# Two transformer blocks on one core: who clears the semaphores between programs, where the list's scatter is waited for, and the order of the states' inputs

## The chip, the cores and the metric

One core of a Trainium2 chip runs the whole kernel in one launch. The time is device microseconds; the shown one is the median of three runs. Five engines have instruction streams of their own: TensorE (PE; its weight loads are listed as PEld), VectorE (DVE), ScalarE (ACT), GpSimd (POOL) and SyncE (SP), which issues most DMAs.
## The reference, cut to what matters

```python
def reference(x, ...):                      # x: 1 x 2048 x 1024
    x = first_block(...)                    # retention and pooling, then 32 experts (top 4), then a gated projection, norm
    return second_block(x, ...)             # latent attention beside a state space model, output projection

# first block, experts
logits = hn @ router_w + router_b
top_vals, top_idx = lax.top_k(logits, 4)    # each token goes to 4 of 32 experts
...
# second block
z = rms_norm(x) @ w_in                      # columns: q 256, kv 128, k_rope 64, g_attn 512, u_ssm 512, g_ssm 512
attn = mla_attention(z_q, z_kv, z_kr, positions, ...)      # 4 heads, 2048 x 2048 scores
ssm = s5_bidirectional(u_ssm, lam, log_dt, b, c, d_skip)   # 32 groups of 16 channels, 64 complex states, both directions
```

The state space part is computed by chunks of T = 8 steps: tables A1 (powers times b) bring a chunk's inputs into a state, tables G (powers times c) bring a state to the outputs, and "lags" holds the response of outputs to inputs at distances of -7 to 7 steps inside a chunk; the skip weight d is added at distance 0.

## The kernel before, in words

The kernel is a row of seven programs (functions named ..._phase), each a block of five instruction streams with semaphores of its own: mixer, experts, combine, states, attention, outputs, output. At a block's end every engine drains and all meet at a barrier. Then, for all but the last program, `clear_semaphores` (line 64) opens a block in which SP alone resets the finished program's semaphores (the next program gets the same numbers) while the other four go to the second barrier. A semaphore allocated through `S["keep"]` lives on and is not cleared. The lists of names (lines 223, 997, 1614, 2076, 2408 and 2863, with a few more in the first three and the last) give 76, 38, 37, 30, 44 and 14 semaphores.

**Mixer, the end.** For each of 16 tiles of 128 tokens DVE works out the places of the tile's tokens in the experts' lists (`pos_cur`, `tok_cur`, lines 605 and 606), and POOL scatters the tokens' numbers there with four indirect DMAs (line 398), 64 in all. After the loop POOL waits until all have landed (line 405). The last tile's scatter is among the last things in the program.

**Experts, the beginning.** POOL makes an identity (line 98), reads table entries into registers (line 1013), loads the first 128 token numbers of the first expert's list (`ids`, line 1084) and gathers their rows (line 1090). SP waits for those numbers (`ids_in`, 32) before its first load of weights; from there on it streams 25 pieces an expert, 800 in all, into a ring of five stages (line 1056), ACT makes the high half (line 1129) and DVE the low half (line 1260) of each, and PE multiplies.

**States.** SP loads lam and log_dt, then b, u (two DMAs, columns of z from DRAM, into the place of X), c (8 DMAs) and d_skip. DVE works out powers and b_bar, A1 for direction 0 and then 1, then eight parts of G. ACT copies C out of PSUM after PE's 16 transposes; then it rearranges a half of u by groups (`u_perm`, line 2180, in region_a, whose second half A1 of direction 1 fills later), copies 8 banks of PE's transposes into U, and does the same for the second half of u, once the first half's transposes are done. DVE waits for all 16 groups of transposes (`u_ps`, line 2270) before A1 of direction 1. PE transposes A1 (line 2321), forms the states (line 2329), ACT copies them to X (line 2192), and PE multiplies b_bar and G to the lags (line 2343), which ACT copies (lines 2198 to 2201) and POOL completes: skip times identity, plus two sums (lines 2153 to 2157). SP stores U, then, when G is complete, G (4.6 MB), then loads attention's first inputs into the place of A1T (two weights, two gains, positions, two column blocks of z), which may begin when the states are copied (`s_act`), then stores the lags, and waits for all three stores.

**Attention, the beginning.** SP loads z's q columns and copies the lags to the table `toep`. DVE scales w_uq and w_ukv by the gains (lines 2604, 2606) before PE may transpose them. POOL makes the identity, zeroes half of `qr_bf` (line 2518) and writes 32 frequencies (line 2521), from which DVE forms the angles (line 2609 on), ACT the sines (2533, 2534), and DVE the rotated keys. ACT's squares of z_q and z_c (lines 2538, 2539), a pair per tile, stand behind the sines; DVE waits for all of them (`sumsq`, line 2632), scales z's rows, and PE transposes them.

Of the kernel before, what the change touches and what calls it, by code (L numbers as in the profile page):

```python
# [63 lines left out]
def clear_semaphores(nc, s):  # L64
    with nc.Block() as block:
        @block.sync
        def _(sp):
            for signal in s.values():
                sp.sem_clear(signal)

# [47 lines left out]
def mixer_phase(nc, I, S):  # L118
# [3 lines left out]
    with ExitStack() as ctx:  # L122
# [86 lines left out]
        pos_cur = sb("pos_cur", [P, TOPK], I32)  # L209
        tok_cur = sb("tok_cur", [P, 1], I32)  # L210
# [23 lines left out]
        s.update({n: S["keep"].enter_context(nc.semaphore(n)) for n in ('scattered',)})  # L234
# [135 lines left out]
        def _(pool):  # L370
# [34 lines left out]
            pool.wait_ge(s["scattered"], 16 * TOPK * TILES)  # L405

# [671 lines left out]

# [898 lines left out]
T = 8  # L1977
# [49 lines left out]
def states_phase(nc, I, S):  # L2027
# [3 lines left out]
    with ExitStack() as ctx:  # L2031
# [26 lines left out]
        u_perm = region_a[:, T * SSM_W:2 * T * SSM_W].rearrange("p (g s h) -> p g s h", g=GS, s=T)  # L2058
# [17 lines left out]
        names = """params b_in c_in u_in skip_in ident_ready raw_ps raw_sb ang_ready sines c_ps C_ready u_ps  # L2076
# [34 lines left out]
        def _(sp):  # L2111
            for n, name in enumerate(("s5_lam_re_2", "s5_lam_im_2")):
                sp.dma_start(raw[:, n, :], I[name][0].rearrange("d (q g) p -> (d q) (g p)", g=2)).then_inc(s["params"], 16)
            sp.dma_start(logdt[:, :], I["s5_log_dt_2"][0].rearrange("d (q g) -> (d q) g", g=2)).then_inc(s["params"], 16)
            for r, name in enumerate(("s5_b_re_2", "s5_b_im_2")):
# [3 lines left out]
            u_t = S["z"].rearrange("(a c s) d -> a c s d", a=CT, s=T)  # L2119
            for a in range(CT):  # L2120
                sp.dma_start(u_rows[:, a, :, :], u_t[a, :, :, Z_U:Z_GS]).then_inc(s["u_in"], 16)
# [9 lines left out]
            sp.wait_ge(s["G_ready"], 2)  # L2131
            sp.dma_start(S["g_aside"], G[:, :, :, :]).then_inc(s["put_aside"], 16)
# [14 lines left out]
        def _(pool):  # L2147
# [3 lines left out]
            pool.wait_ge(s["skip_in"], 16)  # L2151
            pool.wait_ge(s["w_sb"], 16)
            ch.link(pool.tensor_tensor(skip_m, ident[0:GC, 0:GC].unsqueeze(1).to_broadcast([GC, GS, GC]),
                                       skip[:, :].unsqueeze(2).to_broadcast([GC, GS, GC]), ALU.mult))
            middle = lags[:, :, (T - 1) * GC:T * GC]
            ch.link(pool.tensor_tensor(middle, middle, lag0, ALU.add))
            pool.tensor_tensor(middle, middle, skip_m, ALU.add).then_inc(s["lags_ready"], 1)

        @block.scalar
        def _(act):  # L2160
# [4 lines left out]
            act.activation(cos, ang, ACT.Sin, scale=0.5).then_inc(s["sines"], 1)  # L2165
            for n in range(4):
# [7 lines left out]
            for n in range(16):  # L2174
                a, b = n // 8, n % 8
                if b == 0:
                    act.wait_ge(s["u_in"], 16 * CT)
                    if a > 0:
                        act.wait_ge(s["u_ps"], n)
                    act.activation(u_perm, u_rows[:, a, :, :].rearrange("p s (g h) -> p g s h", h=GC),  # L2180
                                   ACT.Copy).then_inc(s["u_by_group"], 1)
                act.wait_ge(s["u_ps"], n + 1)
                act.activation(U[:, 4 * b:4 * b + 4, a * P:(a + 1) * P],
                               PS[5 + n % 3][:, :].rearrange("p (g c) -> p g c", g=4), ACT.Copy).then_inc(s["u_sb"], 1)
# [19 lines left out]
        def _(dve):  # L2204
# [87 lines left out]
        def _(pe):  # L2292
# [11 lines left out]
            for n in range(16):  # L2304
                a, b = n // 8, n % 8
                if n > 2:
                    pe.wait_ge(s["u_sb"], n - 2)
# [1100 lines left out]
```

## Time and profile before

| | |
|---|---|
| median of three runs | 5543.3 us (5541.6 to 5545.59) |
| the profiled execution's own time | 5537.53 us |
| its span, first to last instruction | 5535.9 us |
| busy: PE / DVE / ACT / POOL | 94% / 58% / 39% / 11% |

The six changes of program cut the span into stages. Busy us of PE, DVE and ACT, the mean TensorE clock granted (1.00 is full speed) and the DMA engines' busy share in each:

| stage | us | PE | DVE | ACT | clock | DMA |
|---|---|---|---|---|---|---|
| 0 to 950, mixer | 950 | 882.7 | 462.7 | 236.7 | 0.98 | 0.75 |
| 950 to 3528, experts | 2578 | 2510.5 | 1850.0 | 1254.6 | 0.99 | 0.64 |
| 3528 to 4231, combine | 703 | 653.9 | 279.9 | 186.7 | 0.97 | 0.32 |
| 4231 to 4364, states | 133 | 66.7 | 81.5 | 67.8 | 0.76 | 0.47 |
| 4364 to 5128, attention | 764 | 725.1 | 333.5 | 273.3 | 0.97 | 0.04 |
| 5128 to 5227, outputs | 99 | 84.0 | 13.6 | 12.3 | 0.92 | 0.45 |
| 5227 to 5536, output | 309 | 255.7 | 199.9 | 145.0 | 0.91 | 0.38 |

The page counts waiting, branching, clearing and DMA-issuing instructions as idle; they are found by their source line. In a timeline a bracket holds the idle time of the engine before an instruction and what ended it. The landing of a DMA is counted from the start of its issue.

### The profile page before, as it was taken

Reading aid. Unit: us, or ns where it says so; the run is one execution under the profiler, and the core shown is the slowest. Engines: PE = TensorE matmul, PEld = TensorE weight load, DVE = VectorE, ACT = ScalarE, POOL = GpSimd, SP = SyncE. Lnnn points to the kernel's source line nnn. Section 1 sums busy time; section 2 is a strip of 40 time slices with the busy share of each in tenths; the row PEclk is TensorE's granted clock in tenths of the full one; section 3 lists DMA queues with packets and bytes.
Section 4 is the critical chain, followed back from the end, with each engine's and each line's share of the span. In section 5 each row is a group of like instructions: output and inputs, shape, how many; then the busy total and the mean of one; then the engine's idle time right before and its main releaser. Section 6 shows DMA issues by size and latency. Waiting matters only on the chain. (4 is left out here: it accounts for less than half of the span.)

```text
span 5535.9 us, 78003 instructions
## 1 busy us (share of the span) xinstructions
PE 5178.5 (94%) x25453; PEld 3527.3 (64%) x25454; DVE 3221.1 (58%) x6021; ACT 2176.3 (39%) x3294; POOL 633.3 (11%) x865
## 2 busy tenths in 40 slices
PE   7999996899999999999999999799996599999698
PEld 4666664566666666666666666455554488888365
DVE  5444444667676777777777777644343544444166
ACT  4222221444444445555555555222223533333154
POOL 0000000000000000000000000101000299300000
PEclk9999997899999999999999999899998799999899
DMA  8777774656556567777777776522322300000533
GB/s 287 232 258 227 251 238 144 218 163 191 179 173 196 161 201 235 235 235 235 235 235 235 235 235 216 176 99 102 110 98 87 105 5 9 7 7 7 181 113 104
DMA packets 432864, 921.87 MB, mean 167 GB/s; under 512 B 62960, under 2 KB 87984, under 8 KB 432048
## 3 DMA queue, kind: packets, MB, share of 16 engines
q1 hardware_dynamic: 372208, 758.67, 42.2%
q10 hardware_dynamic: 33216, 87.05, 4.9%
q0 software_dynamic: 27280, 74.02, 4.1%
q8 instruction: 101, 1.65, 0.1%
q14 instruction: 59, 0.48, 0.0%
HBM read 774.11 MB, written 147.59 MB: 166 GB/s over the span
## 5 line engine op out<-in xcount | busy, mean ns | idle before, releaser
L1260 DVE TENSOR_TENSOR w_lo_gate<-stage,w_hi 128x1024 bf16<-128x1024 f32 (+1 forms) x800 | 929.8, 1179 | 188.1 <-ACT w_hi L1129 131.0
L1129 ACT ACTIVATE w_hi<-stage 128x1024 fp32r<-128x1024 f32 (+1 forms) x800 | 791.5, 1017 | 577.9 <-PE GU L950 297.9
L947 PE MATMUL GU<-w_hi,x_hl 128*128 128x512 f32 x2048 | 859.2, 420 | 17.7 <-DVE x_hl L1265 7.6
L948 PE MATMUL GU<-w_hi,x_hl 128*128 128x512 f32 x2048 | 810.8, 396 | 0.0
L950 PE MATMUL GU<-w_lo_gate,x_bf 128*128 128x512 bf16 x2048 | 499.4, 382 | 0.0
L947 PEld LDWEIGHTS GU<-w_hi,x_hl 128*128 128x128 f32 x2048 | 386.0, 188 | 133.6 <-issue 27.4
L947 PE MATMUL Y<-w_hi,a_hl 128*128 128x512 f32 x1024 | 456.7, 446 | 1.7 <-DVE a_hl L1271 1.7
L948 PEld LDWEIGHTS GU<-w_hi,x_hl 128*128 128x128 f32 x2048 | 387.0, 189 | 82.7
L948 PE MATMUL Y<-w_hi,a_hl 128*128 128x512 f32 x1024 | 404.4, 395 | 0.0
L950 PEld LDWEIGHTS GU<-w_lo_gate,x_bf 128*128 128x128 bf16 x2048 | 174.9, 98 | 255.4 <-issue 89.9
L2672 DVE TENSOR_REDUCE ntop<-SC 128x1 f32<-128x2048 f32 x64 | 146.7, 2292 | 269.8 <-PE SC L2781 269.8
L1135 ACT ACTIVATE acted<-pre 128x256 f32<-128x256 f32 (+1 forms) x304 | 131.7, 433 | 412.5 <-DVE pre L1288 392.2
L950 PE MATMUL Y<-w_lo_gate,a_bf 128*128 128x512 bf16 x1024 | 287.8, 383 | 0.0
L1090 POOL DMA_INDIRECT rows<-hn,ids x77 | 78.8, 1024 | 1779.5 <-PE TX L1480 1744.1
L2806 PE MATMUL O<-shared 128*128 128x128 f32 x2048 | 265.0, 275 | 0.2 <-ACT shared L2579 0.2
L1284 DVE TENSOR_TENSOR pre<-GU,b_gu 128x512 f32<-128x512 f32 x256 | 175.8, 687 | 132.3 <-PE GU L950 131.6
L2806 PEld LDWEIGHTS O<-shared 128*128 128x128 f32 x2048 | 246.2, 191 | 1.8 <-ACT shared L2579 0.5
L789 PE MATMUL TR<-mixer_stage,c_all 128*128 128x512 f32 x512 | 231.1, 603 | 9.9 <-DMA mixer_stage<-w_out_rows 9.3
L947 PEld LDWEIGHTS Y<-w_hi,a_hl 128*128 128x128 f32 x1024 | 193.2, 189 | 53.1 <-DVE a_hl L1271 2.1
L1913 PE MATMUL G<-w_lo_gate,hT 128*128 128x512 f32 x512 | 225.2, 598 | 0.7 <-ACT hT L1704 0.7
L947 PE MATMUL Z<-w_in_hi,x_hi 128*128 128x512 f32 (+1 forms) x512 | 212.7, 415 | 3.2 <-ACT x_bf L1716 2.3
L948 PEld LDWEIGHTS Y<-w_hi,a_hl 128*128 128x128 f32 x1024 | 193.8, 189 | 33.8
(613 smaller groups left out, 9274.3 us busy)
## 6 DMA issues: line engine op xcount, KB each, us to landing
stage<-in_expert_w_gate_up_dram SPq DMA_DIRECT2D x512, 512.0 KB, 5.1
stage<-in_expert_w_down_dram SPq DMA_DIRECT2D x224, 512.0 KB, 6.2
mixer_stage<-w_in_lo SPq DMA_DIRECT2D x150, 512.0 KB
mixer_stage<-in_w_out_dram SPq DMA_DIRECT2D x65, 512.0 KB, 9.3
expert_rows<-zero_y SPq DMA_DIRECT2D x64, 512.0 KB
mixer_stage<-w_out_rows SPq DMA_DIRECT2D x64, 512.0 KB
b_gu<-in_expert_b_gate_up_dram ACTq DMA_DIRECT2D x128, 256.0 KB, 4.7
expert_rows<-acted ACTq DMA_DIRECT2D x64, 512.0 KB, 3.0
```

Source lines behind the costliest of these rows:

```text
L789: mm = pe.matmul(out, catT[:, k, :], rows[:, q, :], start=(part == 0 and pair == 0 and q == 0), stop=(part == 1 and pair == 1 and q == 1))
L947: pe.matmul(out, high(k), w_high(k), start=(k == first), stop=False)
L948: pe.matmul(out, low(k), w_high(k), start=False, stop=False)
L950: mm = pe.matmul(out, short(k), w_low(k), start=False, stop=(k == last))
L1090: pool.indirect_dma_start(rows[:, :], None, S["hn"], bass.IndirectOffsetOnAxis(ap=ids[:, :], axis=0)).then_inc(s["rows_in"], 16)
L1129: act.activation(w_hi[:, c, ks, :], staged, ACT.Copy).then_inc(s["hi_done"], 1)
L1135: act.activation(act_of(c)[0:n], gate[0:n], ACT.Tanh, scale=ALPHA / 2).then_inc(s["tanh_ready"], 1)
L1260: dve.tensor_tensor(w_lo[:, c, ks, :], staged, w_hi[:, c, ks, :], ALU.subtract).then_inc(s["lo_done"], 1)
L1284: ch.link(dve.tensor_tensor(pre[:, :], GU[c][:, :], b_gu[:, cols], ALU.add))
L1913: mm = pe.matmul(G[:, n * BANK:(n + 1) * BANK], hT[:, k, :], w_gate[:, k, n * BANK:(n + 1) * BANK], start=(k == 0), stop=(k == KD - 1))
L2672: dve.tensor_reduce(ntop[:, h % 2:h % 2 + 1], SC[:, :], AX, ALU.min).then_inc(s["max_done"], 1)
L2806: mm = pe.matmul(O[:, h * P:(h + 1) * P], c_rows(kt), probsT[:, j, kt % 4 * P:(kt % 4 + 1) * P], start=(kt == 0), stop=(kt == TILES - 1))
```

## The change

Three things are changed together. (1) The semaphores between programs are dealt out to five engines, every fifth to each, in place of SP clearing all. (2) POOL's wait for the scatter's increments moves from the end of the mixer to the experts' program, behind the identity; the scatter's sources and its semaphore are allocated outside both programs, ahead of everything else. (3) In the states' program u is loaded first and handled ahead of C on ACT and PE, its second half rearranged into a place of its own; the store of G moves behind the loads for attention; the lags are completed by DVE and not POOL; DVE also scales attention's two weights there. In attention's program ACT squares z_c first, and POOL writes the frequencies before it zeroes `qr_bf`.

```diff
 def clear_semaphores(nc, s):
+    signals = list(s.values())
     with nc.Block() as block:
         @block.sync
         def _(sp):
-            for signal in s.values():
+            for signal in signals[0::5]:
                 sp.sem_clear(signal)
+        @block.gpsimd
+        def _(pool):
+            for signal in signals[1::5]:
+                pool.sem_clear(signal)
...
+        @block.tensor
+        def _(pe):
+            for signal in signals[4::5]:
+                pe.sem_clear(signal)

# mixer_phase: pos_cur, tok_cur and the semaphore come from S (two_blocks), allocated once
-        s.update({n: S["keep"].enter_context(nc.semaphore(n)) for n in ('scattered',)})
+        s["scattered"] = S["scattered"]
...
             with pool.Fori(0, TILES) as t:
                 body(t)
-            pool.wait_ge(s["scattered"], 16 * TOPK * TILES)

# expert_phase, POOL
             make_identity(pool, ch, ident[:, :], s["ident_ready"])
-
+            pool.wait_ge(S["scattered"], 16 * TOPK * TILES)
+            pool.sem_inc(s["ids_seen"], 1)

# states_phase: a second place for the rearranged u
-        u_perm = region_a[:, T * SSM_W:2 * T * SSM_W].rearrange("p (g s h) -> p g s h", g=GS, s=T)
+        u_perm = [r[:, T * SSM_W:2 * T * SSM_W].rearrange("p (g s h) -> p g s h", g=GS, s=T) for r in (region_a, region_b)]
...
# SP
+            for a in range(CT):
+                sp.dma_start(u_rows[:, a, :, :], u_t[a, :, :, Z_U:Z_GS]).then_inc(s[f"u_in{a}"], 16)
             for r, name in enumerate(("s5_b_re_2", "s5_b_im_2")):
...
-            for a in range(CT):
-                sp.dma_start(u_rows[:, a, :, :], u_t[a, :, :, Z_U:Z_GS]).then_inc(s["u_in"], 16)
...
             sp.dma_start(S["u_aside"], U[:, :, :]).then_inc(s["put_aside"], 16)
-            sp.wait_ge(s["G_ready"], 2)
-            sp.dma_start(S["g_aside"], G[:, :, :, :]).then_inc(s["put_aside"], 16)
             sp.wait_ge(s["s_act"], DQ)
...
+            sp.wait_ge(s["G_ready"], 2)
+            sp.dma_start(S["g_aside"], G[:, :, :, :]).then_inc(s["put_aside"], 16)
             sp.wait_ge(s["lags_ready"], 1)
# POOL
-            pool.wait_ge(s["skip_in"], 16)
-            pool.wait_ge(s["w_sb"], 16)
-            ch.link(pool.tensor_tensor(skip_m, ...))
-            ch.link(pool.tensor_tensor(middle, middle, lag0, ALU.add))
-            pool.tensor_tensor(middle, middle, skip_m, ALU.add).then_inc(s["lags_ready"], 1)
# ACT, now ahead of the copies of C
+            for a in range(CT):
+                act.wait_ge(s[f"u_in{a}"], 16)
+                act.activation(u_perm[a], u_rows[:, a, :, :].rearrange("p s (g h) -> p g s h", h=GC),
+                               ACT.Copy).then_inc(s["u_by_group"], 1)
+            for n in range(16):
+                copy_u(n)
...
# DVE
                 if d == 1:
-                    dve.wait_ge(s["u_ps"], 16)
+                    dve.wait_ge(s["u_ps"], 8)
...
+            dve.wait_ge(s["skip_in"], 16)
+            ch.link(tt(skip_m, ...))
+            dve.wait_ge(S["gains_in"], 32)
+            dve.wait_ge(S["w_q_in"], 16)
+            for k in range(2):
+                dve.tensor_scalar(w_uq[:, k, :, :], w_uq[:, k, :, :], gain_q[:, k:k + 1], -A_SCALE, ALU.mult, ALU.mult)
+            dve.wait_ge(S["w_kv_in"], 16)
+            dve.tensor_scalar(w_ukv[:, :, :], w_ukv[:, :, :], gain_kv[:, :], None, ALU.mult)
+            middle = lags[:, :, (T - 1) * GC:T * GC]
+            dve.wait_ge(s["w_sb"], 16)
+            ch.link(tt(middle, middle, lag0, ALU.add))
+            tt(middle, middle, skip_m, ALU.add).then_inc(s["lags_ready"], 1)
# PE: the 16 groups of transposes of u now stand ahead of the 16 transposes of C
...
# attention_phase, POOL
-            ch.link(pool.memset(qr_bf[ROPE_D:P, :, :, :], 0.0))
-            pool.sem_inc(s["bf_zeroed"], 1)
             for j in range(ROPE_HALF):
                 last = pool.memset(freq[:, j:j + 1], INV_FREQ[j])
             last.then_inc(s["freq_ready"], 1)
+            pool.wait_ge(s["freq_ready"], 1)
+            ch.link(pool.memset(qr_bf[ROPE_D:P, :, :, :], 0.0))
+            pool.sem_inc(s["bf_zeroed"], 1)
# ACT
+            act.wait_ge(S["z_keys_in"], 32)
+            for t in range(TILES):
+                act.activation(squares[:, t, Q_RANK:], z_c[:, t, :], ACT.Square, accum_out=ss[:, 1, t:t + 1])
             act.wait_ge(s["wT_ps"], 1)
...
                 act.wait_ge(z_ins[t // 4], 16)
-                act.wait_ge(S["z_keys_in"], 32)
-                act.activation(squares[:, t, 0:Q_RANK], z_q[:, t, :], ACT.Square, accum_out=ss[:, 0, t:t + 1])
-                act.activation(squares[:, t, Q_RANK:], z_c[:, t, :], ACT.Square,
-                               accum_out=ss[:, 1, t:t + 1]).then_inc(s["sumsq"], 1)
+                act.activation(squares[:, t, 0:Q_RANK], z_q[:, t, :], ACT.Square,
+                               accum_out=ss[:, 0, t:t + 1]).then_inc(s["sumsq"], 1)
# DVE and PE: the scales of w_uq and w_ukv and the wait for w_ready are gone from here
```

## Rows read from the trace of the kernel before

**Rows 1.** Stage's us, then PE, PEld, DVE, ACT, POOL busy, clock, DMA share, GB/s

```profile
4231.00:4364.00 133.00, 66.69 (x659) 56.18 (x659) 81.45 (x152) 67.83 (x102) 4.06 (x5) 0.76 0.47 137
```

**Rows 2.** Instructions of line 69 (clears) after the mixer

```profile
L69 SPq EVENT_SEMAPHORE_RANGE_CLEAR  x76: 25/30/49, 960.4 to 965.1; - x76
```

**Rows 3.** Sequencers' instructions of line 122 (mixer's end): duration ns, start us

```profile
L122 DVEq DRAIN  x1: 284/284/284, 949.5 to 949.5; - x1
L122 POOLq COMPARE_BRANCH  x1: 38/38/38, 954.7 to 954.7; - x1
L122 POOLq DRAIN  x1: 5295/5295/5295, 954.9 to 954.9; - x1
```

**Rows 4.** POOL's drains at the experts' end, then at the combining program's

```profile
L967 POOLq DRAIN  x1: 8634/8634/8634, 3489.5 to 3489.5; - x1
...
L1577 POOLq DRAIN  x1: 5284/5284/5284, 4125.5 to 4125.5; - x1
```

**Rows 5.** Timeline of POOL, 925 to 1035: start us, us, what

```profile
946.60 1.18 POOL L398 DMA_INDIRECT tok_list<-tok_cur,pos_cur  x1 [0.31 <-issue]
...
967.88 1.16 POOL L1084 DMA_DIRECT2D ids<-tok_list  x2 [1.79 <-issue]
```

**Rows 6.** Waits, whole span: engine line, releaser, us in total, times, longest

```profile
ACT w_hi L1129 <- DMA stage<-in_expert_w_down_dram: 68.4, 63, 2.7
```

**Rows 7.** Timeline of SP, states' beginning

```profile
4235.82 1.45 SPq L2118 DMA_DIRECT2D G<-in_s_b_re_dram  x2
...
4240.12 2.46 SPq L2121 DMA_DIRECT2D X<-z  x2
```

**Rows 8.** DMA issues, same stretch: KB each, median us to landing

```profile
X<-z SPq DMA_DIRECT2D x2, 2048.0 KB, 12.2
```

**Rows 9.** Timeline of DVE, states' program

```profile
4255.48 1.28 DVE L2206 TENSOR_TENSOR G<-per_state,G 128x512 f32<-128x512 f32 x2
...
4284.27 4.49 DVE L2206 TENSOR_TENSOR G<-b_bar,pw 128x2048 f32<-128x2048 f32 x2 [10.90 <-PE PS L2311]
```

**Rows 10.** Timeline of ACT, states' program

```profile
4270.77 0.60 ACT L2183 ACTIVATE U<-wide 128x512 f32<-128x512 f32 x1 [0.26 <-PE wide L2311]
...
4275.10 3.64 ACT L2180 ACTIVATE region_a<-X 128x4096 f32<-128x4096 f32 x1
```

**Rows 11.** Timeline of PE, states' program

```profile
4327.61 7.16 PE L2343 MATMUL PS<-G,b_bar 64*16 64x128 f32 x128 [1.73 <-ACT X L2192]
```

**Rows 12.** Timeline of POOL, states' end and attention's beginning

```profile
4343.66 1.04 POOL L2153 TENSOR_TENSOR per_state<-ident,skip 16x512 f32<-16x512 f32 x1 [108.53 <-ACT region_a L2201]
...
4367.57 1.24 POOL L2518 MEMSET qr_bf<- 64x1024 bf16 x1
```

**Rows 13.** Timeline of SP, states' end

```profile
4335.11 0.33 SPq L2132 DMA_DIRECT2D g_aside<-G  x1
...
4340.90 14.05 SPq L2141 DMA_DIRECT2D shared<-z  x2
4354.99 3.30 SPq L2143 DMA_DIRECT2D lags<-region_a  x1
4366.62 2.02 SPq L2425 DMA_DIRECT2D probs<-z  x4
```

**Rows 14.** DMA issues, same stretch

```profile
g_aside<-G SPq DMA_DIRECT2D x1, 4608.0 KB, 14.4
...
shared<-z SPq DMA_DIRECT2D x1, 512.0 KB, 7.9
```

**Rows 15.** Timeline of DVE, attention's beginning

```profile
4370.32 0.17 DVE L2609 CAST pos_f<-shared 128x16 f32<-128x16 int32 x1 [0.97 <-POOL freq L2521]
...
4387.11 0.17 DVE L2632 TENSOR_SCALAR ss<-ss 128x16 f32<-128x16 f32 x1 [4.98 <-ACT scan L2539]
```

**Rows 16.** ACT's groups, 4366 to 4388: count, busy us, mean ns

```profile
L2538 ACT ACTIVATE scan<-probs 128x256 bf16<-128x256 f32 x16 | 6.5, 404 | 0.0
L2539 ACT ACTIVATE scan<-shared 128x128 bf16<-128x128 f32 x16 | 4.8, 298 | 0.0
```

More of the change, by code:

```diff
@@ L67, in _ @@
         def _(sp):
-            for signal in s.values():
+            for signal in signals[0::5]:
                 sp.sem_clear(signal)
+        @block.gpsimd
+        def _(pool):
+            for signal in signals[1::5]:
+                pool.sem_clear(signal)
+        @block.scalar
+        def _(act):
+            for signal in signals[2::5]:
+                act.sem_clear(signal)
+        @block.vector
+        def _(dve):
+            for signal in signals[3::5]:
+                dve.sem_clear(signal)
+        @block.tensor
+        def _(pe):
+            for signal in signals[4::5]:
+                pe.sem_clear(signal)
 def rsqrt(dve, ch, y, x, t, done=None):
@@ L208, in mixer_phase @@
         posf = sb("posf", [P, TOPK])
-        pos_cur = sb("pos_cur", [P, TOPK], I32)
-        tok_cur = sb("tok_cur", [P, 1], I32)
+        pos_cur, tok_cur = S["pos_cur"], S["tok_cur"]
         cnt_i = sb("cnt_i", [P, E], I32)
@@ L2074, in states_phase @@
         tmp_g = [t[:, 0:g_size].rearrange("p (q s h) -> p q s h", q=part_g, s=SLOTS) for t in (wide, per_state)]
-        names = """params b_in c_in u_in skip_in ident_ready raw_ps raw_sb ang_ready sines c_ps C_ready u_ps
+        names = """params b_in c_in u_in0 u_in1 skip_in ident_ready raw_ps raw_sb ang_ready sines c_ps C_ready u_ps
             u_sb u_by_group powers_ready b_ready G_ready A1_ready a_ps a_sb s_ps s_act w_ps w_sb lags_ready
@@ L2173, in _ @@
             last.then_inc(s["C_ready"], 1)
[L2174 to L2184, printed above, removed]
             for d in range(2):
@@ L2297, in _ @@
             mm.then_inc(s["raw_ps"], 1)
+            for n in range(16):
+                a, b = n // 8, n % 8
+                if n > 2:
+                    pe.wait_ge(s["u_sb"], n - 2)
+                pe.wait_ge(s["u_by_group"], a + 1)
+                for g in range(4):
+                    src = u_perm[a][:, 4 * b + g, :, :].rearrange("p s h -> p (s h)")
+                    mm = pe.transpose(PS[5 + n % 3][:, g * P:(g + 1) * P], src, ident[:, :])
+                mm.then_inc(s["u_ps"], 1)
             pe.wait_ge(s["c_in"], 16 * 8)
@@ L2303, in _ @@
                     mm.then_inc(s["c_ps"], 1)
[L2304 to L2307, printed above, removed]
-                pe.wait_ge(s["u_by_group"], a + 1)
-                for g in range(4):
-                    src = u_perm[:, 4 * b + g, :, :].rearrange("p s h -> p (s h)")
-                    mm = pe.transpose(PS[5 + n % 3][:, g * P:(g + 1) * P], src, ident[:, :])
-                mm.then_inc(s["u_ps"], 1)
             pe.wait_ge(s["C_ready"], 1)
@@ L2599, in _ @@
             ch = Chain(dve, s["dve_chain"])
-            dve.wait_ge(S["gains_in"], 32)
-            dve.wait_ge(S["w_q_in"], 16)
-            for k in range(2):
-                dve.tensor_scalar(w_uq[:, k, :, :], w_uq[:, k, :, :], gain_q[:, k:k + 1], -A_SCALE, ALU.mult, ALU.mult)
-            dve.wait_ge(S["w_kv_in"], 16)
-            dve.tensor_scalar(w_ukv[:, :, :], w_ukv[:, :, :], gain_kv[:, :], None, ALU.mult).then_inc(s["w_ready"], 1)
             dve.wait_ge(s["freq_ready"], 1)
@@ L2709, in _ @@
             pe.wait_ge(s["ident_ready"], 1)
-            pe.wait_ge(s["w_ready"], 1)
             for k in range(2):
@@ L3357, in two_blocks @@
             "n_long": sb("n_long", [P, 1], I32),
+            "pos_cur": sb("pos_cur", [P, TOPK], I32),
+            "tok_cur": sb("tok_cur", [P, 1], I32),
+            "scattered": ctx.enter_context(nc.semaphore("scattered")),
             "h1": dram("h1", [SEQ, D]),
```

15 lines of the change are left out of this document (10 added, 5 removed).

## The prediction

> **What bounds the kernel now.** TensorE is busy 94% of the span on the page, and a first reading would say that little beside its matmuls matters. The table by stage in the section on the profile says otherwise for the places that the diff touches. I read in this order: the stages, then the sequencers' instructions at the six changes of program (by source line), then each engine's timeline across those stretches, and last the DMA landings. In the states' program TensorE is busy 66.7 of 133 us at a mean granted clock of 0.76 [rows 1], so its chains and transfers bound it. Between programs all five engines stand still while SP clears the finished program's semaphores one by one, 76 of them from 960.4 to 965.1 us after the mixer [rows 2]: 4.7/75 = 0.063 us a clear. No engine has work then, so what is saved there reaches the end.
>
> All below is in the profiled execution's own time (5537.5 us; its span is 5535.9). The median of the runs shown, 5543.3, is 5.8 above it, and I carry that difference over.
>
> [...]
>
> [...]
>
> **Part 3, the states' program.** Before, the two transfers of z's u columns are issued at 4240.12, behind b's, which begin at 4235.82 [rows 7], and land 12.2 us later (the median of the two), about 4253 [rows 8]. In front of b I put them 5.7 us earlier (4.3 of issue, the rest for bytes no longer ahead; an estimate): 4244.5 and 4250. ACT's work on them no longer stands behind C's copies, and the second rearrangement (3.64 us [rows 10]) writes another buffer and waits for nobody's transposes: both are done at 4253.7. 16 copies at a pitch of 0.60 + 0.26 = 0.86 us [rows 10] end by 4267.4, C's transposes and copies behind them at about 4272. DVE stood 10.90 us, from 4273.4 to 4284.27, until all of u's transposes had freed their place [rows 9]; now it needs half of them, done by 4261, and runs on. What is late next: b's tables, behind u in the queue, land at about 4256 for a DVE that reads them at 4255.48 [rows 9]; I charge 0.6 us, 3 at most. C's 4272 is hidden behind DVE's first half (4274) and costs only beyond that. From there on DVE, PE and ACT are 10.3 to 10.8 earlier; I use 10.5.
>
> Now SP. It issued attention's inputs only behind G's store (4335.11), although their place was free once the states were copied, before PE went on at 4327.61 [rows 11, 13]. With 4.6 MB ahead in the queue the two z loads took 14.05 us to issue, and the lags, complete some 4 us after 4343.66 [rows 12], were issued at 4354.99; attention started at 4366.62 [rows 13]. After the change the inputs go out at 4327.6 - 10.5 = 4317.1. The last of them, issued about 2 us before the pair's end at 4354.95 and 7.9 in flight, landed at 4360.9, 11.4 after G's store (4335.11 + 14.4 = 4349.5) [rows 13, 14]; with 2 us to get going that is 4330.5. G's store, issued around 4326, flows behind them: 4330.5 + 14.4 - 2 = 4342.9. The skip product, the sums and the scales of attention's weights are on DVE, which is free from 4324.8 on (each an instruction of about a microsecond); the last sum follows ACT's last copy, 4343.7 - 10.5 = 4333.2, hence lags at 4335, hidden behind G's store. They landed 3.4 after the z loads (2.3 before 4366.62) and land as much after G's store now: 4346.3 in place of 4364.3. Gain 18.0. If the queue has slack and G's store lands at 4325 + 14.4, it is 21.5; the lower end, 9.9, is the third rival's.
>
> [...]
>
> **Part 4, attention's beginning.** DVE waits 4.98 us until 4387.11 for ACT's squares [rows 15], 16 of z_q (6.5 us) and 16 of z_c (4.8) [rows 16]. The z_c half goes to the front of ACT's program, where ACT had nothing to do. The frequencies go ahead of POOL's memset of 1.24 us [rows 12] and the weights' scales are gone from DVE, so the angles, from 4370.32 on [rows 15], and the sines behind them start 1.4 us earlier, and with them the z_q half. Together 6.2 us. The keys' rotation on DVE was done 4.98 us ahead and comes only 1.4 earlier, so it hides up to 6.4. Ends 4.8 and 6.4.
>
> **Sum.** 11.0 + 7.2 + 18.0 + 6.2 = 42.4 us: 5495.1 for a profiled execution, 5543.3 - 42.4 = 5501 for the median; its own range is 5496 to 5506.
>
> **Rivals.**
> The drain follows the landing. If POOL's DRAIN does its 5.3 us only after the last DMA has landed, the barrier stays at 960.2 and part 2 is lost: 5508. For it: every long drain of [rows 3, 4] began after a landing, so none shows the other order. Against it: it was long though nothing was left to land.
> The clears don't divide: 11.0 goes, 5512. No row speaks for or against.
> SP's issue is slow by itself. If 4335.48 to 4354.95 (19.5 us) is what these seven DMAs cost, small pieces and not the queue ahead, G's store is issued at 4336.6 and lands at 4351, the lags at 4354.4; part 3 gives 9.9: 5509. Against it: u's two transfers issue in 2.46 us with little in the queue [rows 7].
> Slower. pos_cur and tok_cur now lie ahead of everything (20 bytes a partition), so each later buffer, the stages for the 800 pieces of expert weights among them, has another address. If writes there were slower, pieces would come late. ACT waits for w_down's pieces 63 times, 68.4 us in all [rows 6], so the slack is not everywhere. It decides from 42.4/800 = 0.053 us uncovered a piece; at 0.10 us the time is 5501 + 80 = 5581. No row shows an address that costs.
> Swallowed: each part takes the place of a wait just as long, 5541. Against it: at each barrier all engines stand.
>
> **Chances.** Forecast 0.42; drain 0.25; issue 0.15; clears 0.12; slower 0.04; swallowed 0.02. The first four are faster by over 0.2% (11 us, about what a measurement of this kernel can tell from no change), 0.94; within it 0.02; slower 0.04. The range 5490 to 5517 holds those four with their ends; what it leaves out are two losses at once (5519) and the last two cases.
>
> **What would show it.** Right: POOL's drain after the mixer from about 947.9 to 953.2, with at most 16 clears on a sequencer behind it and token numbers loaded at about 957; no idle of 10.9 us on DVE in the states; from the states' first DMA (4234.5) to attention's first, 132.1 us before, about 113 after; DVE's step on the sums 14.3 us into attention's program, not 20.5. Wrong: a drain that still ends 5.3 after the last landing, clears that follow each other across engines, a b load that DVE waits for by more than 3 us, a z load that again takes SP 12 us to issue, more DMA waits of ACT in the experts' stretch.

## The result, and the profile after

The changed kernel takes 5508.9 us (median of six runs, 5502.3 to 5510.0) beside 5543.4 for the kernel before (six runs, 5541.6 to 5545.6): 0.9939 of it, with a 95% interval from 0.9929 to 0.995. The forecast was 5501, 8 us lower, and its range, 5490 to 5517, holds the time. The profiled execution took 5508.6 us (span 5506.9). The profiled execution of before, 5537.5, lies 5.9 under its own median, so the two traces show 29 of the 34.6 us.

The stages of the kernel after, between its clears (columns as in [rows 1]: us, busy time of PE, PEld, DVE, ACT and POOL, clock, DMA share, GB/s); the states' stage answers to [rows 1]:

```profile
963.10:3529.40 2566.30, 2497.49 (x11376) 1674.43 (x11592) 1847.43 (x2823) 1254.55 (x1714) 162.47 (x233) 0.99 0.64 208
...
4232.70:4345.60 112.90, 65.65 (x659) 54.72 (x659) 85.38 (x158) 67.34 (x102) 0.50 (x2) 0.80 0.55 161
4346.30:5102.10 755.80, 719.42 (x4893) 594.59 (x4956) 333.44 (x421) 273.15 (x423) 331.91 (x419) 0.97 0.04 12
```

PE does the same work in the states (65.7 us busy) in a stage 17.6 us shorter. I cut the traces of before and after in this way at each first and last clear. The right pair is the same two kernels again, measured later in one group on one chip (`e10_before` and `e11_after` below). All in us:

```
                                     before  after    gain |  again: before  after   gain
end of the last scatter instruction   947.8   951.6   -3.8 |          941.5  942.2   -0.7
from there to the end of POOL's drain  12.4     9.5    2.9 |           11.6    8.6    3.0
clears after the mixer                  4.8     1.8    3.0 |            4.8    1.8    3.0
the other five places of clears        10.1     3.9    6.2 |           10.1    3.9    6.2
experts                              2563.4  2566.3   -2.9 |         2565.0 2565.7   -0.7
combining                             700.5   701.5   -1.0 |          700.0  700.7   -0.7
states                                130.5   112.9   17.6 |          129.9  113.3   16.6
attention                             762.5   755.7    6.8 |          762.6  757.3    5.3
the two output programs               403.8   403.5    0.3 |          402.3  400.7    1.6
drain's end to first clear              0.2     0.2    0.0 |            0.2    0.2    0.0
span                                 5535.9  5506.9   29.0 |         5528.0 5494.4   33.6
```

**Clears.** Instructions of the five clear lines of the kernel after, behind the mixer (columns: count, duration ns min/median/max, first and last start); they answer to [rows 2]:

```profile
L73 SPq EVENT_SEMAPHORE_RANGE_CLEAR  x16: 25/30/49, 961.3 to 962.2; - x16
L78 POOLq EVENT_SEMAPHORE_RANGE_CLEAR  x15: 38/38/47, 961.3 to 962.2; - x15
L83 ACTq EVENT_SEMAPHORE_RANGE_CLEAR  x15: 41/41/46, 961.3 to 962.2; - x15
L88 DVEq EVENT_SEMAPHORE_RANGE_CLEAR  x15: 54/54/60, 961.3 to 962.5; - x15
L93 PEldq EVENT_SEMAPHORE_RANGE_CLEAR  x15: 56/56/58, 961.4 to 963.0; - x15
```

All five begin together: the clears divide. But the lists don't run at one pace. The starts lie 0.06 us apart on SP and POOL, 0.07 on ACT, 0.08 on DVE and 0.12 on TensorE (medians; TensorE's 14 steps take 1.67 us), so TensorE ends last and sets the barrier.

**The drain.** The sequencers' instructions at the mixer's end, as in [rows 3]:

```profile
L146 POOLq DRAIN  x1: 13122/13122/13122, 947.9 to 947.9; - x1
L146 DVEq DRAIN  x1: 284/284/284, 953.3 to 953.3; - x1
```

and POOL's timeline around it, as in [rows 5] (start us, us, what, idle before):

```profile
950.39 1.18 POOL L421 DMA_INDIRECT tok_list<-tok_cur,pos_cur  x1 [0.30 <-issue]
963.40 0.21 POOL L122 MEMSET ident<- 128x128 f32 x1 [11.83 <-POOLq L69]
...
965.95 1.15 POOL L1106 DMA_DIRECT2D ids<-tok_list  x2 [1.88 <-issue]
```

POOL's sequencer reaches the drain at 947.9, while three of the last tile's four scatter instructions are not yet done (the last ends at 951.57). The last increment of their semaphore is at 958.39 and the drain ends at 961.05, 2.66 us behind it. So the drain was not over before the landing, as the forecast had it. The load of the first token numbers begins 14.4 us behind the end of the last scatter instruction, where the forecast has 9.3 and the kernel before 20.1.

**States.** SP's timeline of the kernel after, as in [rows 7, 13]:

```profile
4234.30 1.38 SPq L2139 DMA_DIRECT2D X<-z  x2
4235.72 12.70 SPq L2143 DMA_DIRECT2D G<-in_s_b_re_dram  x2
...
4316.99 0.38 SPq L2155 DMA_DIRECT2D shared<-in_w_uq_dram  x1
...
4319.82 5.41 SPq L2161 DMA_DIRECT2D shared<-z  x2
4325.28 3.31 SPq L2163 DMA_DIRECT2D g_aside<-G  x1
4333.83 0.33 SPq L2165 DMA_DIRECT2D lags<-region_a  x1
4346.64 1.48 SPq L2455 DMA_DIRECT2D probs<-z  x3
```

From the first DMA of the states (4232.97) to the first of attention (4346.64) it is 113.7 us, against 132.1. The two z loads take SP 5.4 us to issue in place of 14.05. The price of u's place in front is seen on b: its two first pieces take 12.7 us to issue. DVE's timeline shows what that costs, and that the 10.90 us of [rows 9] are gone:

```profile
4255.27 1.29 DVE L2221 TENSOR_TENSOR G<-per_state,G 128x512 f32<-128x512 f32 x2 [1.17 <-DMA G<-in_s_b_im_dram]
...
4266.36 4.49 DVE L2221 TENSOR_TENSOR G<-b_bar,pw 128x2048 f32<-128x2048 f32 x2
4270.88 2.29 DVE L2221 TENSOR_TENSOR region_a<-G 128x2048 f32<-128x2048 f32 x1
4273.32 4.49 DVE L2221 TENSOR_TENSOR G<-b_bar,pw 128x2048 f32<-128x2048 f32 x2
```

DVE waits 1.17 us for b, then works on into the second half (4273.32) without an idle time in front.

**Attention.** DVE in attention's beginning, as in [rows 15]:

```profile
4348.51 1.00 DVE L2635 CAST pos_f<-shared 128x16 f32<-128x16 int32 x1 [14.70 <-POOL freq L2549]
...
4361.45 0.17 DVE L2658 TENSOR_SCALAR ss<-ss 128x16 f32<-128x16 f32 x1 [0.30 <-ACT scan L2571]
```

DVE's step on the sums stands 14.8 us into the program (20.5 before), and its wait for ACT is 0.30 us in place of 4.98.

**What went the other way.** The mixer's own end is 3.8 us later in this trace, though nothing before its barrier was changed but addresses. Windows of before and then of after, same columns:

```profile
761.00:764.00 3.00, 2.04 (x7) 0.87 (x5) 0.05 (x1) 1.14 (x4) 0.00 (x0) 1.00 0.89 345
764.00:767.00 3.00, 3.00 (x8) 1.33 (x7) 0.00 (x0) 0.00 (x0) 0.00 (x0) 1.00 0.95 345
```

```profile
761.00:764.00 3.00, 0.82 (x6) 0.52 (x5) 0.47 (x2) 1.14 (x4) 0.00 (x0) 1.00 0.74 232
764.00:767.00 3.00, 3.00 (x4) 1.15 (x5) 0.00 (x0) 0.00 (x0) 0.00 (x0) 0.54 0.96 367
```

PE's timeline of after has the cause of the first half:

```profile
763.84 3.40 PE L810 MATMUL TR<-mixer_stage,c_all 128*128 128x512 f32 x4 [2.17 <-DMA mixer_stage<-w_out_rows]
```

In the kernel before this wait for a piece of weights is 0.96 us. It is 1.2 longer here (the DMA moved 232 in place of 345 GB/s in 761 to 764), and behind that the granted clock is 0.54 in 764 to 767, where before had 1.00: its products are 1.7 us later again, 2.9 in all. Whether the addresses brought that wait isn't shown, but they aren't needed for such a difference: `e1_clears` and `e2_states` below, which leave the mixer as it was and ran in one group, end their last scatter instruction 3.9 us apart. The experts' beginning is of the same kind. PE's first products of the kernel before and after:

```profile
992.16 0.61 PE L948 MATMUL GU<-w_hi,x_hl 128*128 128x512 f32 x1
992.59 0.42 PE L947 MATMUL GU<-w_hi,x_hl 128*128 128x512 f32 x1
```

```profile
992.46 0.63 PE L969 MATMUL GU<-w_hi,x_hl 128*128 128x512 f32 x1
992.88 0.43 PE L968 MATMUL GU<-w_hi,x_hl 128*128 128x512 f32 x1
```

The first product starts 1.4 us earlier after the change (987.60, before 989.01), but the clock rises 0.3 us later (0.50 from the first product to 992.3 in both traces, 1.00 in 993 to 994), so twelve of the first run at 0.63 us and not eight.

### The profile page after: what moved, and what is told of

It is laid out like the page before. It is cut to its first block and busy times, and to the rows that moved or that the text cites. A ratio compares the mean times of both kernels' runs of the same rounds, so it can differ in the third digit from the quotient of the medians.

```text
span 5506.9 us, 77588 instructions
## 1 busy us (share of the span) xinstructions
PE 5150.5 (94%) x25057; PEld 3525.0 (64%) x25454; DVE 3222.5 (59%) x6024; ACT 2175.2 (39%) x3294; POOL 628.4 (11%) x862
## 3 DMA queue, kind: packets, MB, share of 16 engines
q8 instruction: 102, 1.67, 0.1%
## 5 line engine op out<-in xcount | busy, mean ns | idle before, releaser
L971 PE MATMUL GU<-w_lo_gate,x_bf 128*128 128x512 bf16 x1920 | 481.4, 381 | 7.7
L971 PE MATMUL Y<-w_lo_gate,a_bf 128*128 128x512 bf16 x960 | 273.3, 383 | 4.4
L810 PE MATMUL TR<-mixer_stage,c_all 128*128 128x512 f32 x512 | 230.8, 603 | 14.7 <-DMA mixer_stage<-w_out_rows 14.2
```

Source lines behind the costliest of these rows:

```text
L810: mm = pe.matmul(out, catT[:, k, :], rows[:, q, :], start=(part == 0 and pair == 0 and q == 0), stop=(part == 1 and pair == 1 and q == 1))
L971: mm = pe.matmul(out, short(k), w_low(k), start=False, stop=(k == last))
```

## The experiments

Ratios are against the kernel before on the same chip, whose median was 5541.4, 5530.5 and 5528.1 us in the three groups of four. A ratio isn't the quotient of the two medians; the two can differ by 0.0005, and microseconds given behind a ratio are worked out from the ratio. "Landing" is the last increment of the scatter's semaphore in the trace.

### 1 to 3. Each part alone, and 4, the clears as ranges

`e1_clears` is the kernel before with the new `clear_semaphores`; `e2_states` is it with the edits of the states' and attention's programs; `e3_wait` is it with

```diff
-        pos_cur = sb("pos_cur", [P, TOPK], I32)
-        tok_cur = sb("tok_cur", [P, 1], I32)
+        pos_cur, tok_cur = S["pos_cur"], S["tok_cur"]
-            pool.wait_ge(s["scattered"], 16 * TOPK * TILES)      # mixer
+            pool.wait_ge(S["scattered"], 16 * TOPK * TILES)      # experts
+            pool.sem_inc(s["ids_seen"], 1)
```

> The kernel before with one part of the change, the clears dealt to five engines. Theory: the five lists run beside each other, each at its engine's own pace as seen in the changed kernel, and TensorE's list sets the end; first to last clear falls from 15.1 us over the six places to about 6, so the kernel is 9.1 us faster (5534). Rival: what is gained behind the mixer is given back at once in the experts' program, because its first products then run longer at the lower TensorE clock and wait for weight pieces anyway; then the six places still show 9.1, but the stretch of the experts is some 1.7 us longer and the time is 5536 or more.

Measured 5529.7, ratio 0.9983 (0.9974 to 0.9992), 9.4 us. The six places take 5.7 us together where the kernel before has 14.9, 9.2 less, and the last of TensorE's fifteen clears behind the mixer again starts 1.7 us after its first. The experts took 2563.9, 0.5 more, where the rival has 1.7. That speaks against the rival, but it is one trace, and the same kernel's stretch differs by 1.6 between two traces (experiment 9); the time's own interval, 4 to 14 us, holds both.

> The kernel before with the edits in the states' and attention's programs alone. Theory: these two carry 17.5 and 6.7 us of the change by themselves, 24 us (5519), whatever the clears and the scatter do. Rival: part of it needed the other two parts, or was the mixer's and the experts' chance: then it is under 20 us (5523 or more).

Measured 5512.5, ratio 0.9949 (0.9936 to 0.9963), 28 us with 20 to 36 in the interval. The trace gives 113.0 us for the states and 756.0 for attention, 24 less together: the part carries itself.

> The kernel before with the moved wait for the scatter alone (and pos_cur, tok_cur and the semaphore in the outer scope, so every later address shifts). Theory now: a drain that POOL reaches before the landing ends about 2.7 us after the landing, not 5.3 after it and not 5.3 after its own start, so the barrier opens 2.7 to 2.9 us earlier against POOL's last scatter instruction (9.5 us behind its end in place of 12.4): 5540. The prediction's reading was 7.2 us (5536) with the barrier open at 5.5 behind that instruction; its rival none (5543), 12.4 behind it. A cost of the shifted addresses would show as more DMA waits of ACT in the experts' stretch, 0.05 us or more a piece.

Measured 5538.1, ratio 0.9995 (0.9986 to 1.0004): by the time alone it can't be told from nothing. The trace tells it. The drain

```profile
L122 POOLq DRAIN  x1: 12713/12713/12713, 949.5 to 949.5; - x1
L122 DVEq DRAIN  x1: 284/284/284, 954.9 to 954.9; - x1
```

ends at 962.18, 2.67 us behind the landing (959.51) and 9.1 behind the end of the last scatter instruction. The moved wait is worth 5.48 - 2.67 = 2.8 us (5.48 is how far behind the landing the drain ends in the kernel before), neither the 7.2 of the forecast nor the zero of its rival.

`e4_range` is the changed kernel with

```diff
-            for signal in signals[0::5]:
-                sp.sem_clear(signal)
...
+            for a, b in runs:                  # neighbouring semaphore numbers, SP alone
+                sp.sem_clear(range(a, b))
```

> The changed kernel, with each place's clears given as ranges of neighbouring semaphore numbers, all on SP: one instruction a range. Theory: an instruction costs its 0.06 us whatever the width of its range; the six places, 5.7 us from first to last clear in the changed kernel, fall below 1 us: 5504 in place of 5509. Rival: a range takes its time by the semaphore, 0.06 us each: 15 us, so about 5518.

Measured 5500.1, ratio 0.9928 (0.9914 to 0.9941). Eight instructions clear all. The one behind the mixer, for 76 semaphores, and the one behind the experts', for 38:

```profile
L76 SPq EVENT_SEMAPHORE_RANGE_CLEAR  x1: 163/163/163, 960.0 to 960.0; - x1
```

```profile
L76 SPq EVENT_SEMAPHORE_RANGE_CLEAR  x1: 88/88/88, 3525.9 to 3525.9; - x1
```

0.16 us for 76 is 0.002 a semaphore: it does grow with the width, but thirty times slower than by single instructions. The six places take 0.7 us together, 5.0 less than with five engines, and 14.2 less than before. The ratio's interval overlaps the changed kernel's, so these 5.0 are the traces' and not the times'.

### 5 and 6. POOL's drain

```diff
             with pool.Fori(0, TILES) as t:          # e5_drains, the kernel before
+                pool.drain()
                 body(t)
```

> The kernel before with a drain of POOL ahead of the scatters of every tile in the mixer's loop, where POOL otherwise waits. Theory: the 5.3 us of POOL's last drain are work that has grown with the 64 indirect DMAs since the last one (64 of them 5.3 us, 231 DMAs of the experts' program 8.6, none 0.04 to 1.4); with only four since the drain of the tile before it is near 4.0, the fit's intercept, or less, and the time 1 us less (5540). Rival: it is a fixed price of any indirect DMA still on POOL's books: 5.3 as before, 5541. If the drains inside the loop hold POOL up against the next tile's scatters, DVE would wait for them and the mixer would grow.

Measured 5524.7, ratio 0.9991 (0.9982 to 1.0000), 5 us. The drains of the loop, and the last one of the mixer:

```profile
L404 POOLq DRAIN  x16: 100/12597/15398, 65.4 to 894.2; - x16
```

```profile
L122 POOLq DRAIN  x1: 375/375/375, 946.0 to 946.0; - x1
```

Both ideas were wrong in size, but the first was right in kind: with four DMAs since the last drain it takes 0.375 us and not 5.295. The fifteen loop drains that follow a tile's scatters are long (11 to 15 us) only because POOL reaches them early: each ends 0.20 to 0.22 us behind the landing of its own tile, while POOL has nothing else to do. The mixer was not held up: its last scatter instruction ends at 940.3, as early as in experiment 6 (940.4). So the 5.3 us depend on the DMAs since the last drain, and can be spent where POOL idles.

```diff
-        block = ctx.enter_context(nc.Block())       # e6_nodrain, the kernel before
+        block = ctx.enter_context(nc.Block(no_gpsimd_drain=True))
```

> The kernel before, the mixer's program left without POOL's drain in front of its barrier (the wait for the scatter stays). Theory: the drain's 5.3 us are on the path alone, nobody needs them, so the barrier opens 7.1 us behind the end of the last scatter instruction in place of 12.4, and the kernel is 5.3 us faster (5536). Rival: the work is not gone but meets POOL's first loads of token numbers, which then take that much longer: then the loads still begin 5.3 us earlier, but the first product is no earlier and the time is 5541.

Measured 5524.7, ratio 0.9994 (0.9985 to 1.0003): the time alone tells it neither from nothing nor from the theory's 5.3 us. The drain was not gone. It stands at the end of the next block, that of the clears (line 65), beside SP's 76 clears:

```profile
L65 POOLq DRAIN  x1: 5295/5295/5295, 946.6 to 946.6; - x1
```

```profile
L69 SPq EVENT_SEMAPHORE_RANGE_CLEAR  x76: 25/30/49, 946.6 to 951.3; - x76
```

The token numbers are loaded earlier by what the two overlap, about 5 us, and neither theory had that reason. The first product of the experts follows: it starts 35.5 us behind the end of the last scatter instruction, against 41.2 in the kernel before. The rival has it no earlier, and falls.

### 7. The order of G's store and attention's inputs

```diff
+            sp.wait_ge(s["G_ready"], 2)             # e7_g_first, the changed kernel
+            sp.dma_start(S["g_aside"], G[:, :, :, :]).then_inc(s["put_aside"], 16)
             sp.wait_ge(s["s_act"], DQ)
...             # attention's seven loads
-            sp.wait_ge(s["G_ready"], 2)
-            sp.dma_start(S["g_aside"], G[:, :, :, :]).then_inc(s["put_aside"], 16)
```

> The changed kernel with G's store issued ahead of attention's inputs again. Theory (the queue's length sets SP's pace): behind G's 4.6 MB the second-last inputs, the two z loads, take some 14 us to issue in place of 5.4, the lags are issued 9 us later than ready, and from the states' last clear before to attention's first DMA there are 122 us in place of 114: 8 us slower than the changed kernel (5517). Rival (SP's issue of these small pieces is slow by itself and the order means nothing): within 2 us of the changed kernel.

Measured 5502.1, ratio 0.9950 (0.9937 to 0.9964), against the changed kernel's 0.9939 and 0.9935, whose intervals overlap it. The trace is clear. SP's timeline:

```profile
4308.16 0.33 SPq L2154 DMA_DIRECT2D g_aside<-G  x1
...
4313.96 13.83 SPq L2163 DMA_DIRECT2D shared<-z  x2
4329.75 1.74 SPq L2165 DMA_DIRECT2D lags<-region_a  x1
4338.68 2.02 SPq L2455 DMA_DIRECT2D probs<-z  x4
```

The z loads take 13.8 us again, and it is 121.3 us from the last clear to attention's first DMA (114.0 in the changed kernel). The same seven transfers cost SP 19.2 us behind G's store and 8.2 ahead of it: 11 us are the store ahead of them in the queue. How much of the other 8.2 is the pieces themselves wasn't tried. Of part 3's 17.6 us, 7.3 are this order; how the rest divides between u in front and the sums on DVE wasn't tried.

### 8 to 11. Did the moved wait or the addresses cost 2.3 us in the experts?

The four runs are `e9_shift`, `e10_before`, `e11_after` and `e12_right`.

After the first four runs all traces with the moved wait had 2565.8 to 2566.4 us in the experts, all others 2563.4 to 2564.2.

```diff
+            "pad_a": sb("pad_a", [P, TOPK], I32),    # e9_shift, the kernel before
+            "pad_b": sb("pad_b", [P, 1], I32),
```

> The kernel before with two unused buffers of the size of pos_cur and tok_cur in the outer scope, so that every later buffer has the address it has in the changed kernel; the wait stays in the mixer. All three kernels with the moved wait lose 2.3 to 3.0 us in the first expert, which none of the three others does. Theory A, the addresses: the experts' stretch, from the last clear before to the first clear behind, grows from 2563.4-2564.2 to about 2566.3 here. Theory B, the moved wait itself, that is a POOL that drained before the landing: it stays at 2563.4 to 2564.2.

The stretch is 2565.6 (one run, 5532.1 us). But the two unshifted kernels on the same chip, experiments 5 and 6, have 2566.3 and 2565.6. So the run doesn't decide, and a control on one chip was needed: the kernel before and the changed kernel, both unedited, and `e12_right`, which is `e3_wait` with

```diff
-            "pos_cur": sb("pos_cur", [P, TOPK], I32),
+            "pos_cur": ctx.enter_context(nc.sbuf_tensor("pos_cur", [P, TOPK], I32, side="right")),
```

and tok_cur likewise.

> The kernel before once more, for its trace beside the three others on the same chip. The stretch of the experts between the clears was 2563.4 to 2564.2 us in three traces of one chip and 2565.6 to 2566.8 in seven others, four of them with old addresses or the old wait; that spread is only a price of the moved wait or of the addresses if this trace shows 2564 and the changed kernel's 2566 on the same chip. Theory now: it is chance (when the first pieces land and when TensorE's clock rises), and this trace lies anywhere from 2563 to 2567.

> The changed kernel once more, to carry the next kernel's comparison and to see how far its stretches repeat: 0.994 of the kernel before; the mixer's barrier open 8.5 to 9.5 us behind the end of the last scatter instruction, states 112.9, attention 755.7, first clears to last as before within 0.1; the mixer's own end wanders by some us from trace to trace.

> The kernel before with the moved wait, but pos_cur and tok_cur at the other end of SBUF, so that no other buffer's address changes. If the addresses cost the 2.3 us in the first expert, the experts' stretch is 2564 here; if the moved wait does, 2566 to 2567; if it is chance, either, whatever the trace of the kernel before shows. POOL's drain, begun before the landing, ends 2.5 to 3 us after it, as in the two kernels before with the moved wait.

In their traces the experts took 2565.0, 2565.7 and 2564.2. With the moved wait and old addresses the stretch is the shortest of the three, which speaks against the wait as the cause; one trace of a stretch that wanders this far doesn't settle it. For the addresses it stays open: seven traces with the old ones have 2563.4 to 2566.3 (mean 2564.7), six with the new ones 2565.6 to 2566.8 (mean 2566.1). The ranges overlap, and the kernel before itself has 2563.4 and 2565.0, more apart than the 1.4 us between the means. (`e13_best` is left out, since its stretch holds a drain.) Of the times, the kernel before against itself gave 1.0001 (0.9991 to 1.0011), the changed kernel's ratio repeated, 0.9935 (0.9921 to 0.9948), and `e12_right` is a single run of 5523.7 us. Its drain ends 2.66 us behind its landing.

### 12. A version that combines what was found

`e13_best` is the changed kernel with the range clears, the mixer's block without POOL's drain, and pos_cur and tok_cur on the right.

> The changed kernel with the clears as ranges on SP, the mixer's program left without POOL's drain, and pos_cur and tok_cur at the other end of SBUF. Theory: clears 5.7 to under 1 us in all (that alone was 0.9928 against 0.9939 of the kernel before); DVE's end opens the mixer's barrier, some 2 us behind the end of the last scatter instruction in place of 9.5; then the landing, 6.9 us behind it, decides, and the first token numbers are loaded at about 8.5 in place of 13.7. Together 8 to 9 us under the changed kernel, 0.992 of the kernel before by 0.0015 more: 0.9925 or less. Rival: the experts' first products wait for the first weight pieces, not for the token numbers, and most of the 5 us at the mixer's end is lost there: 4 to 5 us under the changed kernel.

Measured 5488.0 beside 5493.8 for the changed kernel on the same chip, ratio 0.9925 (0.9912 to 0.9939): 5.8 us by the two medians, near the rival's size but not for its reason.

```profile
L72 POOLq DRAIN  x1: 6508/6508/6508, 941.4 to 941.4; - x1
...
L72 SPq DRAIN  x1: 7/7/7, 941.6 to 941.6; - x1
```

The clears' own block has POOL's drain at its end too. It ends at 947.90, once more 2.66 behind the landing (945.24), and all engines stand there. The work for the first token numbers' load begins at 950.05, 10.9 us behind the last scatter instruction (12.8 in the changed kernel beside it, 11.8 in `e4_range`, 8.5 expected). So beyond the range clears the version gains 0.9 us there. It has the lowest time of this study, but its ratio can't be told from `e4_range`'s 0.9928, and its interval overlaps the changed kernel's too. Drains in the tile loop, which by experiment 5 would leave some 0.2 of the 2.66 us (an estimate), and a clears' block without the drain were not tried together with it.

## Why the prediction was right, and where not

**Forecast.** Faster, by 42.4 us of its own working; 29.0 in one pair of traces, 33.6 in the other, 34.6 by the medians. The sign is right, and the time is 8 us above the forecast: outside the forecast's own 5496 to 5506, inside the stated 5490 to 5517, which was drawn around the rivals too. In the second pair the four parts give 34.1 of the 42.4: part 1 lacks 1.8, part 2 4.2, part 3 1.4 and part 4 0.9. There all four errors have one sign and add up.

**Part 1 (11.0), right in kind, too large.** 9.2 us. The mis-sized term is "by 0.063", SP's pace for all five lists, with 0.8 off for the blocks: TensorE's list steps at 0.12 us. The longest lists have the 16, 8, 8, 7, 9 and 3 clears of the text in the trace of after, and the other engines are not five times as slow, the end without a gain, but take 0.06 to 0.12 us a step beside SP's 0.06. No run shows the 0.8 us for the way into and out of six blocks. What stands in its place behind the mixer: from the drain's end to the first clear 0.2 us in both kernels, and from the last clear's start to POOL's first instruction 0.3 us before (965.1 to 965.43) and 0.4 after (963.0 to 963.40). `e1_clears` gives the same 9.2 alone.

**Part 2 (7.2), the step that failed.** "Moved ahead of the landing it runs from 947.8 to 953.1, beside it." Begun before the landing, the drain of 64 DMAs ended 2.66 or 2.67 us behind it in all seven traces that have one; begun after it, it takes 5.28 to 5.30. It gains 2.8 (2.9 and 3.0 in the pairs). The argument from the equal 5.3 us of two programs with 64 DMAs was half right: the length does go with their number (four: 0.375), but the drain doesn't end before the landing. The first rival had the order right and the size wrong. Why 2.66 us and not 5.3 stay behind the landing is open: seven drains begun 3.9 to 10.5 us ahead of it all leave the same. Three rivals' times lie nearer to the 5508.9 measured than the forecast's does, this one's 5508, SP's 5509 and the clears' 5512, and that is luck: this one takes part 2 as nothing and the other three as forecast, and the mechanisms of the other two didn't show (the clears divide, and SP's is answered below). The added sem_inc, tens of ns in the text, took 17 ns.

**Part 3 (18.0), right.** 17.6 and 16.6. Against the last clear before it, which was 1.56 us earlier, the steps of the text came out so: attention's inputs out at 84.3 (82.9 forecast), G's store landed at 109.8 (108.7), the lags at 112.6 (112.1). DVE's wait for b was 1.17 and not 0.6 us. Against that clear u's two transfers landed 5.6 and 5.3 us earlier (4250.4 and 4255.9 before, 4243.2 and 4249.0 after), where the text's estimate is 5.7. No run shows its "2 us to get going" as such; the nearest are the loads of 0.2 to 16 KB at the states' beginning, which land 1.6 to 1.8 us behind the start of their issue in both traces. The last of attention's inputs landed at 4331.0 (4322.8 + 8.2), 14.0 us behind the first one's issue at 4316.99, where the text has 11.4 + 2 = 13.4. Experiment 7 shows the cause that the text gave for SP's slow issue, G's store ahead in the queue, for 11 of the 19.2 us; the third rival, which lets all 19.5 stand, falls.

**Part 4 (6.2), right.** 6.8 and 5.3; the step on the sums is 14.8 us into the program (14.3 forecast), in each of the six traces with this part. How the gain divides between the order of the squares, the frequencies and the weights' scales wasn't tried.

**What no step held.** In the first pair 7.4 us: the mixer's end 3.8 late, the experts 2.9 and the combining 1.0 longer, 0.3 back. In the second pair these are 0.7, 0.7 and 0.7 with 1.6 back. Of the 3.8 the trace shows 2.9 to be one wait of PE and the clock behind it; the ends of the mixer's scatter differ by 0.7 us between these two kernels in the second pair, and by 3.1 to 5.8 among the four kernels of one group, whatever they change. I took one trace's stretches as fixed; they aren't: the mixer's wanders by up to 5.8 us, the experts' by up to 2.9 with the same addresses.

**Slower.** ACT's waits for w_down's pieces are 66.5 us in 56 (68.4 in 63 before, [rows 6]), and what the addresses may cost in the experts is about 1.4 us by the means. That is nothing near 0.053 us for each of 800 pieces.

**Swallowed.** This rival falls with the 34.6 us.

## What to carry to other kernels

Where all engines meet at a barrier, list each engine's last instruction and its length: a wait moved past it is worth only what the next-latest one leaves, here 2.8 us, since the drain ended 2.66 us behind the landing of the same DMAs. Keep POOL's drain short by draining in its idle time (0.375 us at the barrier in place of 5.295, experiment 5), clear semaphores by range (0.7 us in the six places in place of 5.7, experiment 4), and issue small urgent loads ahead of a large store in one queue, since the issuing engine itself was held behind it (SP for 19.2 us in place of 8.2, experiment 7). And compare stage by stage with the same kernel traced twice, before a microsecond is given a cause.

## What the runs showed of the hardware

- Single clears of semaphores step at 0.06 us on SP and POOL, 0.07 on ACT, 0.08 on DVE, 0.12 on TensorE, the five engines at the same time; a range of 76 takes 0.16 us in one instruction.
- POOL's drain after indirect DMAs: begun after the landing 5.28 to 5.30 us for 64, 0.375 for four; begun before it, 2.66 to 2.67 behind the landing for 64 (seven traces), 0.20 to 0.22 for four (fifteen). Behind 77 indirect and 154 direct ones it is 8.63 to 8.64, so the direct ones weigh less, or the growth isn't straight; that wasn't separated.
- A block left without POOL's drain hands it to the next block's end (5.295 us in experiment 6, 6.508 in `e13_best`).
- Seven loads of attention's inputs took SP 19.2 us to issue behind a store of 4.6 MB in the same queue, and 8.2 us ahead of it (experiment 7).
